# Order of splits and sums in the projections, first rows loaded later, a clearing in three pieces

### What is the reference?

```python
def _block(x, shift_prev, wkv_prev, pool_prev, ...):
    xn = _rmsnorm(x, g_mix_pre)
    proj = jnp.einsum('btd,de->bte', xn, w_in)          # 1024 -> 4864 columns
    ps = proj[..., :D_SHIFT]
    ps_prev = jnp.concatenate([shift_prev[:, None, :].astype(ps.dtype), ps[:, :-1]], axis=1)
    mixed = (ps + (ps_prev - ps) * mu_shift).astype(f32)
    r, k, v = mixed[..., :o1], mixed[..., o1:o2], mixed[..., o2:o3]
    ...                                                   # decay, rates, gate from low-rank parts
    s_new, o = _wkv_recurrence(wkv_prev.astype(f32), rh, wh, kh, vh, kk, ah)
    ...                                                   # group norm, bonus, pooling mixer, merge
    x = x + _rmsnorm(merged @ w_out, g_mix_post)
    h = _rmsnorm(x, g_ffn_pre)
    gt, up = jnp.split(h @ w_ffn_in, 2, axis=-1)
    x = x + _rmsnorm((jax.nn.silu(gt) * up) @ w_ffn_out, g_ffn_post)
```

### What was edited?

In the first group ScalarE makes the high parts of weight slabs 1 and 2 before it squares x, and VectorE their remainders before it folds the squares; the sums are made after the third job of the first group (in the others after the second) instead of after the first, and spread after the fifth (in the others the fourth) instead of after the second; ScalarE keeps the first row behind slab 7 instead of slab 4. VectorE makes the remainders of x of the second group two jobs earlier. The ten loads of constants of phase B leave their place before the first job's store and go to the third group; the rows of the first chunk are loaded behind the last weights. In B, `m3` was cleared whole by VectorE; now a sixth is cleared there, a sixth by VectorE in the first turn, and the rest by GpSimd in the third.

```diff
             for i in range(2, 10):
                 load_w(i)
-            for dst, name in ((first.kk, "kk"), ... (first.w1, "w1")):
-                sp.dma_start(dst, io[name]).then_inc(first.first_in, 16)
-            sp.dma_start(first.wiclr[64:P], io["wiclr"]).then_inc(first.first_in, 16)
             for j, (s, g) in enumerate(JOBS):
                 t0, n = GROUPS[g]
-                if j == job0(NG - 1) + 4:
+                if j == job0(2) + 2:
+                    for dst, name in ((first.kk, "kk"), ... (first.w1, "w1")):
+                        sp.dma_start(dst, io[name]).then_inc(first.first_in, 16)
+                    sp.dma_start(first.wiclr[64:P], io["wiclr"]).then_inc(first.first_in, 16)
+                if j == used(0) + NSLAB - NST - NWRAW + 2:
                     sp.wait_ge(ss_done, done(NG - 1))
...
             hi_x(0, range(2, KB))
+            hi_w(act, 1)
+            hi_w(act, 2)
             squares(0)
-            for i in range(1, NST):
+            for i in range(3, NST):
                 hi_w(act, i)
-                if i == 4:
+                if i == 7:
                     keep_row(0)
...
-            fold(0)
             lo_w(dve, 1, wl_done)
             lo_w(dve, 2, wl_done)
+            fold(0)
+            lo_w(dve, 3, wl_done)
             mean_square(0)
-            lo_w(dve, 3, wl_done)
...
-                    for k in ((2 * i - 18, 2 * i - 17) if g == 0 else (i - 3,)):
+                    for k in ((2 * i - 14, 2 * i - 13) if g == 0 else (i - 3,)):
...
-                if i == 0:
+                if i == (1 if g else 2):
                     sums(g)
-                if i == 1:
+                if i == (3 if g else 4):
                     spread(g)
...
                 if q >= 0:
                     carry_state(q, u2, n2)
+                if t == 2:
+                    for w in (0, 2):
+                        pool.memset(m3[:, :, :, w], 0.0).then_inc(S["m3p"], 1)
...
-            dve.memset(m3[:], 0.0).then_inc(S["m3z"], 1)
+            dve.memset(m3[:, 0, :, 1], 0.0).then_inc(S["m3z"], 1)
...
                 if t == 0:
+                    dve.wait_ge(S["m3z"], done(0))
+                if t == 1:
                     dve.wait_ge(cons, landed(NCONST - 1))
-                    dve.wait_ge(S["m3z"], done(0))
+                    dve.wait_ge(S["m3z"], done(1))
+                if t == NPRE:
+                    dve.wait_ge(S["m3p"], done(1))
...
+                    if t == 0:
+                        dve.memset(m3[:, 1, :, 1], 0.0).then_inc(S["m3z"], 1)
                     for l in levels(n):
```

More of the change, by code:

```diff
@@ L250, in _ @@
                 load_w(i)
-            for dst, name in ((first.kk, "kk"), (first.ka, "ka"), (first.bicl, "bicl"), (first.hsel, "hsel"), (first.wdec, "wdec"),
-                              (first.trip, "trip"), (first.mask, "mask"), (first.lvl, "lvl"), (first.w1, "w1")):
-                sp.dma_start(dst, io[name]).then_inc(first.first_in, 16)
-            sp.dma_start(first.wiclr[64:P], io["wiclr"]).then_inc(first.first_in, 16)
             for j, (s, g) in enumerate(JOBS):
                 t0, n = GROUPS[g]
-                if j == job0(NG - 1) + 4:
+                if j == job0(2) + 2:
+                    for dst, name in ((first.kk, "kk"), (first.ka, "ka"), (first.bicl, "bicl"), (first.hsel, "hsel"), (first.wdec, "wdec"),
+                                      (first.trip, "trip"), (first.mask, "mask"), (first.lvl, "lvl"), (first.w1, "w1")):
+                        sp.dma_start(dst, io[name]).then_inc(first.first_in, 16)
+                    sp.dma_start(first.wiclr[64:P], io["wiclr"]).then_inc(first.first_in, 16)
+                if j == used(0) + NSLAB - NST - NWRAW + 2:
                     sp.wait_ge(ss_done, done(NG - 1))
```

### What did one profiled run look like?

The page is one execution under the profiler, slowest core; times in us unless marked ns, Lnnn a source line. Parts: engine busy times, 40 slices in busy tenths (PEclk is TensorE's granted clock), DMA queues, the critical chain, the costliest instruction groups (busy, mean ns, idle before and its releaser), DMA issues. The chain is left out here.

```text
span 1555.4 us, 34020 instructions; the slowest of 8 cores (1537.6 to 1555.4 us)
## 1 busy us (share of the span) xinstructions
PE 1341.4 (86%) x14149; PEld 1216.3 (78%) x14149; DVE 1008.4 (65%) x1986; ACT 670.6 (43%) x1268; POOL 406.7 (26%) x313
## 2 busy tenths in 40 slices
PE   5979999999868888888888888888786779899996
PEld 5979999998857677777676777777675659799996
DVE  4656545569447777777778787777766337577742
ACT  4211110123336566566656565666435214454531
POOL 1100000047513434333434343324253420200001
PEclk8979999999978999999999999999998759899998
DMA  5721221245320000000000000010100047255650
GB/s 166 217 73 60 82 68 51 71 127 175 121 87 2 23 24 24 24 24 24 4 22 24 24 24 24 24 35 2 39 8 1 8 140 222 82 203 176 209 171 29
DMA packets 81447, 113.33 MB, mean 73 GB/s; under 512 B 13520, under 2 KB 64976, under 8 KB 81296
## 3 DMA queue, kind: packets, MB, share of 16 engines
q1 hardware_dynamic: 81296, 111.16, 23.6%
HBM read 92.53 MB, written 18.61 MB: 71 GB/s over the span
## 5 line engine op out<-in xcount | busy, mean ns | idle before, releaser
L1133 DVE TENSOR_TENSOR b_x<-b_pB,f_space 128x512 f16<-128x512 f32 (+1 forms) x246 | 158.0, 672 | 63.3 <-PE b_pB L1495 62.6
L63 PE MATMUL a_pp<-a_xh,a_wh 128*128 128x280 f32 (+1 forms) x512 | 164.2, 321 | 11.0 <-DVE a_raw L454 5.3
L65 PE MATMUL a_pp<-a_xh,a_wl 128*128 128x280 f32 (+1 forms) x512 | 161.3, 315 | 0.0
L64 PE MATMUL a_pp<-a_xl,a_wh 128*128 128x280 f32 (+1 forms) x512 | 161.2, 315 | 0.0
L1755 DVE TENSOR_TENSOR c_wl<-k_masked,c_wh 128x1024 fp32r<-128x1024 f32 (+1 forms) x76 | 99.2, 1308 | 43.7 <-ACT c_wh L1712 41.7
L1495 PE MATMUL b_pB<-b_t,b_ph 128*128 128x128 f16 (+1 forms) x984 | 94.8, 219 | 35.3 <-DVE b_x L1133 10.1
L1712 ACT ACTIVATE c_wh<-k_masked 128x1024 fp32r<-128x1024 f32 (+1 forms) x76 | 85.5, 1128 | 81.4 <-PE c_pb L65 30.0
L63 PE MATMUL a_pp<-f_xh,a_wh 128*128 128x384 f32 (+1 forms) x312 | 103.4, 331 | 11.8 <-DVE a_wl L228 11.3
L1495 PEld LDWEIGHTS b_pB<-b_t,b_ph 128*128 128x128 f16 (+1 forms) x984 | 59.4, 97 | 66.1 <-ACT b_t L967 28.4
L63 PEld LDWEIGHTS a_pp<-a_xh,a_wh 128*128 128x128 f32 x512 | 98.9, 193 | 14.2 <-DVE a_xl L405 5.0
L463 DVE SCALAR_TENSOR_TENSOR a_out<-a_dif,a_mu,a_raw 128x384 f32<-128x384 f32 (+2 forms) x85 | 80.7, 950 | 45.1 <-DMA s_fm<-a_out 36.9
(11 more groups left out here) (324 smaller groups left out, 3958.0 us busy)
## 6 DMA issues: line engine op xcount, KB each, us to landing
k_masked<-in_w_ffn_in SPq DMA_DIRECT2D x44, 512.0 KB, 3.8
a_wraw<-in_w_in SPq DMA_DIRECT2D x38, 512.0 KB, 4.7
f_space<-s_fm SPq DMA_DIRECT2D x14, 832.0 KB, 5.1
k_masked<-in_w_ffn_out SPq DMA_DIRECT2D x16, 704.0 KB, 5.3
s_fm<-a_out SPq DMA_DIRECT2D x52, 192.0 KB, 2.0
f_space<-in_xT SPq DMA_DIRECT2D x16, 384.0 KB, 8.1
s_fm<-a_out SPq DMA_DIRECT2D x33, 128.0 KB, 1.8
k_masked<-in_w_branch SPq DMA_DIRECT2D x8, 512.0 KB, 6.3
```

The costliest lines, as they stand in the source:

```text
L63: pe.matmul(out, lhs[0], rhs[0], start=first, stop=False)
L64: pe.matmul(out, lhs[0], rhs[1], start=False, stop=False)
L65: return pe.matmul(out, lhs[1], rhs[0], start=False, stop=last)
L1133: dve.tensor_tensor(x16[0:n, hs, 0:n], bank(pB, g % 2, n), lb, ALU.mult).then_inc(S["xm"], 1)
```

### How long did it take before?

| | |
|---|---|
| time, median of 3 | 1555.55 us (1554.7 to 1561.12) |
| the profiled execution: time, span | 1557.37 us, 1555.4 us |
| cores' spans | 1537.6 to 1555.4 us |
| PE, DVE, ACT, POOL busy | 86%, 65%, 43%, 26% of the span |
| weight slabs (512 KB each) in A | 38 loads, 4.7 us from issue to landing (median) |
| GpSimd, one remainder of 128x1024 f32 (L228) | 2519 ns (mean of 29) |

### What happened to the run time?

New time over old: 0.995, so faster.

The changed kernel took 1548.73 us (median of 11 runs) against 1556.12 us for the kernel before (11 runs), a ratio of 0.995 with a 95% interval of 0.9937 to 0.9963: by the ratio 7.8 us less, with 5.8 to 9.8 in the interval. On another chip, in a later session, the same pair gave 0.9935 (0.9917 to 0.9953). The profiled execution of the changed kernel took 1544.5 us, 4 us under its median, with a span of 1542.6 us on its slowest core (core 2); comparing the two profiles by their ends therefore overstates the gain.

The account below looks back on a forecast made before the run. TensorE was taken to set the pace in phase A; in phase B the first scores wait for VectorE behind the clearing. The sum 3 + 7 + 3 - 1.5 = 11.5 us won gave 1544 us, range 1535 to 1553.

Parts of the forecast that it names:

- Later groups gain nothing: Phase A, token groups after the second: the change was forecast to win no time there.
- the 9.1 us in three waits for the folded squares: Phase A: TensorE's waits for the folded squares in the kernel before, the longest 4.8 us, which the change was to act on.
- of 6.5 us 3 won: Phase A, 20 to 40 us: TensorE falls 38 matmuls, 6.5 us, short; two more jobs before the sums win 3 us.
- the second gap: Phase A, 80 to 100 us: TensorE falls 74 matmuls, 12.5 us, short, at clock 0.64.
- 7 won, 5 stay: Phase A, 80 to 100 us: of 12.5 us, later sums and earlier remainders of x win 7; about 5 stay.
- 3 won, 1.5 given back: Start of phase B: first scores wait less behind the clearing, 3 us won; later clearing pieces give back about 1.5 us.
- The feared 15 us of clearing on GpSimd: Phase B: GpSimd's clearing delays the next chunk's keys and the second gap stays whole, 1564 us; slower had chance 0.07.

### Why was the prediction right in its range and wrong in its parts?

The forecast was 1544 us (1535 to 1553) and 11.5 us won; the time was 1548.7 and the gain 7.8 us (5.8 to 9.8 in the interval), in a second session 0.65%. For phase A, the projections, it counted 10 us, and phase A did end 9.7 us earlier (441.6 to 431.9, medians of eight cores). That the two agree is luck: the 10 us were to come from the first group (3) and the start of the second (7), and they came from other places. Phase A and the clearing make 12 us by the cores' medians, more than the time fell; in a second trace of the changed kernel phase B's last transposes came 12.0 us earlier and the slowest core ended 8.6 us earlier. Where the rest went wasn't tried.

**Main cause.** In the second to the sixth group of tokens (groups 1 to 5) the sums of squares now come one job later and are spread two jobs later. With only this put back the changed kernel took 1568.4 us beside 1570.4 for the kernel before, a ratio of 0.9994: no gain left. With only this done to the kernel before the ratio was 0.996, and phase A ended 8.4 us earlier. So this part carries the gain. Before, TensorE stood 0.45 to 1.04 us at the start of each of groups 2 to 5, since VectorE folds the squares only after the last evacuation of the group before (2.75 us for the fold), and the first job, 24 matmuls, gives about 4 us for both.

**"Later groups gain nothing" failed.** Their waits in the kernel before add up to only 2.0 us on core 0 from 110 to 312 us, and the forecast counted none of them, though the 9.1 us in three waits for the folded squares, which it did read, have the first of them: 0.45 us at the start of group 2. The granted clock fell behind 17 of 24 of these stands at the starts of groups 2 to 4, to 0.50, the lower of its two levels (1.2 GHz), for 1.7 us of loss each; the median core lost 3.3 us by it. Together 5.9 us were won there, against none forecast.

**The first group: "of 6.5 us 3 won".** TensorE gets two more jobs there before it needs the sums. From 0 to 60 us 1.8 us were won. The step behind it that failed is that VectorE, starting its evacuations later, would catch up because the constants leave the crowded DMA. It did not: its first evacuation began at 44.1 us instead of 34.2 (9.8 us later, where some 6 were counted), its longest wait for a store stayed (7.7, then 8.0 us), and with the constants put back alone the ratio was 0.9933 against 0.9935. VectorE also makes the weight remainders in that loop, so TensorE ran into slab 10 before its remainder was there: 5.0 us lost from 60 to 80 us (0.5 idle before; 4.1 idle and 1.4 of clock after). With the first group's old order and all else changed the kernel came to a ratio of 0.9893, and phase A ended 9.6 us earlier than in the changed kernel. The new order of the first group (splits ahead of squares, later sums, later row) is a loss that the rest of the change pays for; which of its parts costs wasn't run. The forecast had this cost as a stand of 5 us that would stay at the second gap; it saw the late start, but not that weights depended on it.

**The start of the second group: "7 won, 5 stay".** The size was nearly right, though the reading behind it was not: of the 9.1 us of waiting for the folded squares that the forecast named, only 3.8 stood here, and x's remainders and the low clock (4.6 us) made up the rest of the gap. Idle time and low clock from 80 to 110 us, 11.8 us together, became 3.8. With the late sums alone 6.7 stay, since x's remainders are late; with the late sums and the rest of the change but the first group's old order none stay, and phase A ends 10.9 us earlier than with the late sums alone (422.3 against 433.2). By that comparison the earlier remainders of x are a second large gain beside the late sums, hidden in the whole change by the first group's loss; of the other parts in it, moving the constants was worth nothing by itself. The earlier remainders alone weren't run.

**The clearing: "3 won, 1.5 given back".** Phase B's matrix buffer is cleared in pieces instead of whole on VectorE. With the clearing put back whole the way to GpSimd's first state scaling in phase B took 66.5 us instead of 63.9, and the kernel 0.0018 more of the time, within the error: 2 to 2.6 us net, where 1.5 was forecast. The first copies into the buffer came 3.2 us earlier, measured from the first transposes, as counted; some 1.2 us were given back in the first turn. VectorE's clearing fell from 7.74 to 1.34 us, but 5.26 us of the cut are now a wait for ScalarE's exponentials. The feared 15 us of clearing on GpSimd were 5.25 us for both pieces, and the turns of 128 tokens after it took 43.6 to 45.0 us on core 2, against 43.7 to 45.0 with the clearing whole.

The Trainium skill, page "TensorE: Matmul & The Clock Gate", section "What's actually happening", says that the traced ratio of the clock takes two values only, half and full. By that rule a stretch of 0.71 has both in it, and on core 0 of the kernel before it does:

```profile
155.50:156.50 1.00, 1.00 (x11) 1.00 (x11) 0.00 (x0) 0.00 (x0) 0.00 (x0) 1.00 0.00 0
157.50:158.50 1.00, 1.00 (x5) 1.00 (x4) 0.36 (x2) 0.00 (x0) 0.60 (x1) 0.50 0.00 0
```

Elsewhere the traces differ from it, and they decide: with the constants put back, on another chip, core 6 was granted 0.81 in each stretch of 2 us from 176 to 184 us, while TensorE was never idle.

```profile
176.00:178.00 2.00, 2.00 (x12) 2.00 (x11) 1.87 (x5) 0.00 (x0) 0.00 (x0) 0.81 0.11 41
182.00:184.00 2.00, 2.00 (x12) 2.00 (x12) 1.86 (x6) 0.00 (x0) 0.00 (x0) 0.81 0.27 98
```

### What carries over to other kernels?

Put a small dependent step (sums, norms) so far behind its producer that the engine that sets the pace never waits for it, even when that wait is under a microsecond: where the clock fell behind it, here in 17 of 24 cases, the fall cost 1.7 us, more than the stand itself (0.45 to 1.04 us). Read idle time and granted clock together, stretch by stretch, since a list of waits shows only the first. And before an engine's start is delayed, look for everything else that it makes in the same loop: here weight remainders hung on the evacuations, and the order that moved these back cost 9.6 us of phase A.

### What was not expected of the hardware?

The clock reacted to very short stands: 0.17 us idle in one stretch of 5 us and 0.28 in the next, where the sums' matmuls of one column are, and the clock was 0.71 there. In the changed kernel, with the same sums but no stand in front of them, it stayed at 1.00 at all these places on all eight cores. Nor is a stand enough: at seven of the 24 places of the kernel before with 0.45 to 1.04 us of it the clock stayed at 1.00. Whether the stand alone does it, or the stand and the short matmuls together, wasn't told apart.

Moving work on VectorE made small instructions long by laying them beside GpSimd's. The scaling of the diagonal, three instructions, took 0.68 us together in the kernel before:

```profile
29.08 0.68 DVE L427 TENSOR_SCALAR a_diag<-f_space,a_rstd 128x128 f32<-128x128 f32 x3 [0.93 <-POOL a_rstd L304]
```

and 4.76 us in the changed kernel (on all eight cores the first two or three took 4.6 to 4.8 us), which also held up the remainder of slab 4:

```profile
29.77 4.76 DVE L430 TENSOR_SCALAR a_diag<-f_space,a_rstd 128x128 f32<-128x128 f32 x3 [1.22 <-POOL a_rstd L305]
```

GpSimd's timeline of the changed kernel shows two subtractions over the same 4.7 us:

```profile
29.54 4.71 POOL L228 TENSOR_TENSOR a_wl<-a_wraw,a_wh 128x1024 fp32r<-128x1024 f32 x2
```

The Trainium skill, page "SBUF — State Buffer", section "Who interferes with whom", says that VectorE and GpSimd share one pair of ports, that a `tensor_scalar` can take it, and that whoever comes second waits for the whole instruction. The rows agree with that, GpSimd having started 0.23 us earlier. The held-up remainder is what TensorE then waited for, 3.2 us before slab 4:

```profile
35.73 0.69 PE L63 MATMUL a_pp<-f_xh,a_wh 128*128 128x384 f32 x1 [3.23 <-DVE a_wl L228]
```

In the changed kernel the row is spread only after slab 4's job, so about 3 of the 9.8 us by which the first evacuation came later are this hold-up by the rows; it wasn't tried by itself.
